# Round 0's keys and values by seven products, and the block sums made at step 1

**Trace summary.** One profiled execution on the slowest core, in us unless ns is written; L12 is line 12 of the kernel. 1 busy time (PEld: TensorE's weight loads), 2 busy tenths in 40 slices (PEclk: granted clock), 3 DMA queues, 4 the chain that ended last, 5 costly groups with the idle time before them and its releaser, 6 DMA issues.

```text
span 2489.1 us, 28466 instructions
## 1 busy us (share of the span) xinstructions
PE 2470.9 (99%) x11304; PEld 2046.3 (82%) x11304; DVE 2086.8 (84%) x1705; ACT 1511.9 (61%) x1440; POOL 101.8 (4%) x95
## 2 busy tenths in 40 slices
PE   8999999999999999999999999999999999999998
PEld 7888888888888888888888888888888888888887
DVE  6877667899889999879788657777799999999997
ACT  6545555566666666665565555444566776666766
POOL 0000000000000000000000000000000000000000
PEclk9999999999999999999999999999999999999999
DMA  8445446677777777775545646456557777777775
GB/s 280 162 166 204 141 164 203 198 240 235 237 240 235 238 237 239 214 248 182 173 161 185 230 153 220 168 187 237 170 187 236 230 233 230 233 230 230 231 248 163
DMA packets 261956, 522.48 MB, mean 210 GB/s; under 512 B 8976, under 2 KB 9104, under 8 KB 261568
## 3 DMA queue, kind: packets, MB, share of 16 engines
q1 hardware_dynamic: 238496, 473.05, 55.2%
q0 software_dynamic: 22752, 46.55, 10.2%
q10 hardware_dynamic: 576, 1.05, 0.1%
HBM read 476.57 MB, written 2.10 MB: 192 GB/s over the span
## 4 chain that ended last, share of the span: by engine, by line
PE 95%; DVE 2%; ACT 1%; DMA 1%; issue 1%; SPq 0%; DVEq 0%; ACTq 0%
PE acc L829 22%; PE acc L833 22%; PE acc L831 22%; PE misc L829 5%; PE misc L833 5%; PE misc L831 5%; PE misc L874 1%; PE acc L846 1%; PE acc L842 1%; PE acc L844 1%; PE misc L882 1%; PE misc L842 1%; PE misc L846 1%; PE misc L844 1%; DVE w_lo L1866 1%
## 5 line engine op out<-in xcount | busy, mean ns | idle before, releaser
L1866 DVE TENSOR_TENSOR w_lo<-w_raw,w_hi 128x2048 fp32r<-128x2048 f32 (+1 forms) x472 | 1056.9, 2251 | 154.9 <-ACT w_hi L1344 153.6
L1344 ACT ACTIVATE w_hi<-w_raw 128x2048 fp32r<-128x2048 f32 (+1 forms) x472 | 890.6, 1890 | 339.2 <-PE acc L833 224.6
L829 PE MATMUL acc<-w_hi,xt_hi 128*128 128x512 f32 x1164 | 461.1, 396 | 2.4 <-ACT u_b L1347 1.0
L833 PE MATMUL acc<-w_hi,xt_lo 128*128 128x512 f32 x1164 | 453.9, 390 | 0.0
L831 PE MATMUL acc<-w_lo,xt_hi 128*128 128x512 f32 x1164 | 453.1, 389 | 0.0
L829 PEld LDWEIGHTS acc<-w_hi,xt_hi 128*128 128x128 f32 x1164 | 218.7, 188 | 48.8 <-issue 2.1
L833 PEld LDWEIGHTS acc<-w_hi,xt_lo 128*128 128x128 f32 x1164 | 218.5, 188 | 46.5
L831 PEld LDWEIGHTS acc<-w_lo,xt_hi 128*128 128x128 f32 x1164 | 218.9, 188 | 43.8
L1866 DVE TENSOR_TENSOR w_lo<-w_raw_more,w_hi 128x2048 fp32r<-128x2048 f32 (+1 forms) x99 | 221.8, 2241 | 30.6 <-ACT w_hi L1344 30.6
L1344 ACT ACTIVATE w_hi<-w_raw_more 128x2048 fp32r<-128x2048 f32 (+1 forms) x99 | 186.4, 1884 | 56.0 <-DVE w_raw_more L1842 14.9
L1846 DVE TENSOR_TENSOR w_raw<-w_raw 128x2048 f32<-128x2048 f32 x76 | 173.6, 2284 | 5.2 <-DMA w_raw<-in_w_in 5.1
(11 more groups left out here) (374 smaller groups left out, 4138.6 us busy)
## 6 DMA issues: line engine op xcount, KB each, us to landing
w_raw<-in_w_in SPq DMA_DIRECT2D x136, 1024.0 KB, 5.1
w_raw<-in_w_ffn_up SPq DMA_DIRECT2D x61, 1024.0 KB, 6.3
w_raw<-in_w_ffn_down SPq DMA_DIRECT2D x42, 1024.0 KB, 5.5
x<-staged POOLq DMA_DIRECT2D x80, 512.0 KB, 6.2
w_raw<-in_w_out SPq DMA_DIRECT2D x32, 1024.0 KB, 5.3
w_raw<-in_w_gate SPq DMA_DIRECT2D x32, 1024.0 KB, 6.5
w_raw<-in_w_down SPq DMA_DIRECT2D x32, 1024.0 KB, 7.2
w_raw<-in_w_up SPq DMA_DIRECT2D x27, 1024.0 KB, 5.2
```

The lines of the kernel that those rows point to most:

```text
L829: nc.tensor.matmul(bank, hi[:, j, :], w_hi[:, t % RING, j, :], start=first and j == 0, stop=False, skip_group_check=shared)
L833: end = nc.tensor.matmul(bank, lo[:, j, :], w_hi[:, t % RING, j, :], start=False, stop=last and j == C - 1, skip_group_check=shared)
L1344: nc.scalar.activation(w_hi[:, t % RING, rows], raw_tile(steps[t].slot)[:, rows], ACT.Copy).then_inc(hi_ready, 1)
L1866: nc.vector.tensor_tensor(w_lo[:, t % RING, rows], raw_tile(steps[t].slot)[:, rows], w_hi[:, t % RING, rows].bitcast(F32), ALU.subtract).t ...
```

**Timings so far.**

| | us |
|---|---|
| median of 3 runs (lowest, highest) | 2491.09 (2490.78, 2491.16) |
| the profiled execution's own time | 2490.94 |
| its span, first to last instruction | 2489.1 |
| TensorE busy | 2470.9 |
| VectorE busy | 2086.8 |
| ScalarE busy | 1511.9 |

**Reference program.**

```python
h = rmsnorm(x, norm_attn[l])
proj = h @ w_in[l]                       # 2048 x 6144
qa, ka, va, qb, kb, vb = jnp.split(proj, splits, axis=-1)
qa = rope(qa...); ka = rope(ka...)       # rotary on the first 32 of 128 dims of a head
ya = dilated_attention(qa, ka, va)       # 8 heads of 128
```

**Modification.** Round 0 keeps its plain q (steps 0 to 3) and takes v and k as one unit behind it, in the first order (steps 4 to 14): P1 G2 P5 U2 P3 P6 U3 P7 G3 P2 P4, where B11, G2, G3 are tiles of v and B12, U2, U3 tiles of k. Alpha stands in bank 3 of `misc`. k is complete at P7 (step 11), gets its rotary there, and is transposed after P2 (step 13); v is complete at P4 (step 14). Round 1 starts at step 15 in place of 12. The block sums are made at step 1, their upper part at step 2, the rest at step 3.

```diff
 def round_order(r):
+    if r == 0:
+        return tiles_of("q") + pair_order(("round", 0))
...
+UNITS["round", 0] = Unit(1, 2, 3)
...
 def turn_steps(r):
+    if r == 0:
+        return ROUND_T[0] + 6, STEP[("round", 0), "P2"]
...
 def rope_step(r, j):
+    if (r, j) == (0, 1):
+        return STEP[("round", r), "P7"]
...
     def block_round(r, weight):
-        if r not in UNIT_ROUNDS:
+        if r == 0:
+            project(weight, cols[:1])
+            with_products(pair_order(("round", r)), weight, cols[2], weight, cols[1])
+        elif r not in UNIT_ROUNDS:
...
     def next_pair(stage, first):
+        if r == 0:
+            group((*stage, 0), first)
+            return unit(stage, 1 - first)
...
     def pair_results(stage):
+        if r == 0:
+            return v1, stage1_k
...
         for r in range(4):
-            if r in UNIT_ROUNDS:
+            if r == 0:
+                project(ROUND_T[0], ("round", 0, 0), 0, after=small_pieces, between=lambda: xt_piece(0, 1))
+                pair_of_columns(("round", 0), small_pieces)
+            elif r in UNIT_ROUNDS:
                 unit_round(r, small_pieces)
             else:
-                block_round(r, 0 if r == 0 else None, 3)
+                block_round(r, 3)
...
-                    if (plain or KIND[r] == "R") and t == ROUND_T[r] + 4 * j + 3:
+                    if (plain or KIND[r] == "R") and (r, j) != (0, 1) and t == ROUND_T[r] + 4 * j + 3:
...
-            if ROUNDS_1 and t == 5:
+            if ROUNDS_1 and t == 2:
                 s_hi_piece("rounds1", sa_hi, sa_sum)
...
-            if ROUNDS_1 and t == 4:
+            if ROUNDS_1 and t == 1:
                 s_sums("rounds1", 0, a_sum_early, sa_sum)
-            if ROUNDS_1 and t == 6:
+            if ROUNDS_1 and t == 3:
                 s_lo_piece("rounds1", sa_lo, sa_hi, sa_sum)
```

More of the change, by code:

```diff
@@ L1137, in _, with block_round @@
             nc.tensor.transpose(acc[:, 0, 0, 0:P], ident[:, :], ident[:, :])
-        def block_round(r, phase, groups):
+        def block_round(r, groups):
             for g in range(groups):
-                project(ROUND_T[r] + 4 * g, ("round", r, g), phase if g == 0 else None, after=small_pieces,
-                        between=(lambda: xt_piece(0, 1)) if (r, g) == (0, 0) else None)
+                project(ROUND_T[r] + 4 * g, ("round", r, g), after=small_pieces)
         def unit_round(r, after):
@@ L1514, in a_free @@
                     act.wait_ge(merged_turned, r)
+                elif r == 0:
+                    pass
                 elif KIND[r] == "R":
@@ L1528, in b_free @@
                     act.wait_ge(merged_ready, r)
-                elif KIND[r] != "R":
+                elif KIND[r] != "R" and r:
                     act.wait_ge(stage_turned, 2 * r)
@@ L1546, in projections @@
                         copy(dst[:, 0:2, :], misc[:, 0, :].rearrange("p (a b) -> p a b", a=2)).then_inc(drained[0], 1)
-                if (plain or KIND[r] != "R") and t == (ROUND_T[r] + 11 if plain else STEP[("round", r), "v3"]):
+                if r and (plain or KIND[r] != "R") and t == (ROUND_T[r] + 11 if plain else STEP[("round", r), "v3"]):
                     read_group(t, ("round", r, 2), v1 if r < 4 else v2, rs)
```

**Estimate beforehand.** TensorE was taken as the bound, busy 99%. Waits of 13.8 us, +0.5 for restarts and -2.73 for fewer matmuls gave +11.5 us: 2502.4 profiled, 2502.6 us median; own range 2500 to 2504.5, wider range 2497.5 to 2506.

**After the run.** Run time stayed within half a per cent, up by 0.46%.

The changed kernel takes **2501.58 us** (median of 5 runs, 2501.31 to 2504.17) against 2491.00 beside it (5 runs, 2490.58 to 2491.16): a ratio of 1.0046, with a 95% interval of 1.0035 to 1.0056. It is slower by some 10.6 us. The profiled execution took 2501.53, its span is 2499.7, which is 10.6 more than before.

The account below looks back on a forecast made before the run.

Parts of the forecast that it names:

- TensorE's saving, -2.73: k and v in round 0 cost 180 matmuls instead of 192, one step of one block less: -2.73 us.
- VectorE's load: Three more splits, four weight sums and five reads put 18.9 us on VectorE, against 11.3 us to spare.
- First wait, 3.3: After P1 in round 0, TensorE waits 3.3 us for split 5, behind the moved block sums and P5's weight sum.
- Second wait, 6.0: Before P5 in round 0, TensorE waits 6.0 us, from 48.3, for the rest of the block sums.
- rival 1: The clock falls in the last wait, so round 1's P1 runs at half speed: +2.5 us, 2505.0; chance 0.14.
- each longer wait is paid for twice: By the skill's throttling rule, each of the two longer TensorE waits costs double; the sum would be 2505.
- The waits of 0.5 at U2 and 0.8 at G3: In round 0, TensorE waits 0.5 us for ScalarE's read of P5 and 0.8 us for split 12.
- B21's landing, 5.9: The tile for P4's weight sum, asked for at 68.1, lets the sum start 5.9 us later (5.1 to 6.2).
- Last wait, 3.2: Round 1's P1 waits 3.2 us for VectorE's copy of k out of bank 1, starting at 93.6.
- Behind that, nothing: After round 1's P1, the old pace returns at no cost; without plain-tile cover, up to 1 us more.
- Rival 2, VectorE catches up: Only the first two waits count and P1 starts when P4 ends: +6.8 us, 2497.9; chance 0.12.
- Rival 3, the cover holds: TensorE never waits in the changed rounds, so the 2.73 us gain stays: 2488.4; chance 0.05.

Follow-up runs that it names:

- Experiment 2: Changed kernel without the five VectorE instructions making the early block sums; a GpSimd constant stands in their place: 2498.30 us, ratio 1.0032.
- experiment 4: Changed kernel with 28 unread transposes ahead of G2 and 40 ahead of P5 in round 0, keeping TensorE busy: 2504.07 us, ratio 1.0057.
- experiment 5: Changed kernel with k's second half copied by ScalarE and the 28 and 40 unread transposes ahead of G2 and P5: 2500.76 us, ratio 1.0041.
- experiment 8: Changed kernel with rest of sums before split 6, k's copy on ScalarE, split 5 before P5's weight sum, ScalarE reading P5 earlier: 2498.96 us.
- experiment 6: Changed kernel with the rest of the block sums at the head of step 3, ahead of split 6: 2502.25 us, ratio 1.0045.
- experiment 3: Changed kernel with the second half of transposed k copied by ScalarE instead of VectorE: 2500.57 us, ratio 1.0040.
- experiment 7: Changed kernel with the rest of the sums ahead of split 6 and k's second half copied by ScalarE: 2498.39 us, ratio 1.0033.
- experiment 9: Changed kernel with the five block-sum instructions on GpSimd instead of VectorE: 2501.36 us, ratio 1.0043.

**Why the prediction was right, and where it was not.**

- **TensorE's saving, -2.73.** Right: twelve matmuls less.
- **VectorE's load.** Right: 18.8 us against 18.9, and it was the cause. Experiment 2 takes five adds away and gains 4.3 in spans and 3.3 in medians; experiments 4 and 5 speed TensorE up early and gain nothing. What the three splits more and the four weight sums cost one by one, no run shows.
- **First wait, 3.3.** It was 3.18.
- **Second wait, 6.0.** This step failed in size: 4.5. VectorE's piece stood where it was forecast (52.09 for 52.02), but TensorE came to it at 49.93 in place of 48.3. The reason is the lower clock. The sum left it out, and rival 1 expected it only from the second wait on; it fell in the first already. The Trainium skill, "TensorE: Matmul & The Clock Gate", Part 1, calls the throttled state the default; the 0.50 behind these two waits agrees with that. The prediction's further step, that each longer wait is paid for twice, was not borne out at the end time: a slow TensorE shortened the next wait, and experiment 5 shows the cost to be nothing.
- **The waits of 0.5 at U2 and 0.8 at G3.** Neither is there. TensorE left P5 at 59.6, forecast 57.2, and so was late enough for both. With the clock up (experiment 4) U2's shows as 0.3.
- **B21's landing, 5.9.** This term was mis-sized: from asking at 68.20 to the sum at 73.29 are 5.1 us, the lower end that was kept for the range. That makes the copy of k 0.7 us earlier, and with it all of the difference at P1 (92.88 against 93.6). Of the nine kernels with the unit seven took 5.1 to 5.2 there, experiment 8 took 5.7 and experiment 6 took 6.3, just above the range: the figure carried over from round 2 was too long for most.
- **Last wait, 3.2.** The mechanism was right (P1 waits for the copy of k, experiment 3 removes it), the size 1.4: the copy was 0.7 us earlier, TensorE 1.1 us later.
- **Behind that, nothing.** Right: the scores are 10.9 us later, the end 10.6, and P6 stands at 107.52, 14.6 behind P1.
- **Rival 1, the clock.** Its mechanism was real but not in this kernel's own profiled execution. The prediction's reason, a late TensorE shortens that very wait, held; experiments 4 and 6, in which TensorE was not late, show the fall ahead of P1. Its price was 1.4 us by the scores of experiments 4 and 6, not 2.5; the medians of experiment 4 are 2.5 apart, so for its other runs the price is open. The changed kernel's runs spread to 2504.17. The last wait falling on the lower clock in some of them would explain it, and experiments 3 and 5, without that wait, spread by only 1.1 and 1.2 us. But experiment 7 has no such wait either and spreads by 3.8, so it stays open.
- **Rival 2, VectorE catches up.** Refuted: B21 came as early as its range allowed, and P1 still waited. VectorE's idle time ahead of the sum did not go: 2.1 us here, of which 1.21 for TensorE, and 2.31 for B21 alone in experiment 4, where TensorE was not late.
- **Rival 3, the cover holds.** Refuted; even without the sums (experiment 2) the unit costs 6.3 us.

Against 2502.6 the kernel measured 2501.58: the waits came out 4.7 us smaller than summed, the clock took 4.0 that the sum did not have. These two are not independent errors. A slow TensorE came later to what VectorE had ready and so waited less. The time followed from VectorE's list with its own waits in it (3.36 us for ScalarE, 2.1 ahead of B21's sum), and there only B21 was off.

One of the prediction's own signs of being wrong was met: TensorE's new idle time before 95 us is 9.1 us, under the 10 it named. The sign took the waits for the loss; the missing part was slow matmuls, 4.0 us, in the waits' place. The other two signs were not met.

Not tried: another buffer for B21's load, so that it could be asked for earlier, and weight sums made off VectorE.

**What to carry to other kernels.**

Where an engine runs beside the bound with little to spare, carry its list forward piece by piece with start times; its share of busy time (84% before and after) does not show what a stretch of 51 us has to spare. Then look for idle time in that engine's own list, since only what comes out there comes off the end: a wait that is taken from the bounding engine alone moves on to its next one, and can even put a fall of the clock where nothing hides it. Saving 2.7 us on the engine that bounds is no gain where it costs 19 us on the one that feeds it and 11 are free.

**What the runs showed that was not expected.**

- The granted clock was at 0.50 behind waits of 3.2 and 4.5 us in the changed kernel, and behind 3.0 and 2.9 us in experiments 4 and 6, but at 1.00 all through P1 behind the wait of 2.92 us in experiment 9, as its windows show. Waits of nearly the same length can go either way. Nor need the fall come with the wait: in experiment 3, behind a wait of 3.25 us, G2's first matmuls, from 42.86 on, started every 0.23 us, and the slow ones, every 0.43, came at 43.84, with TensorE busy again.

```profile
92.00:94.00 2.00, 2.00 (x10) 1.62 (x10) 2.00 (x2) 0.00 (x0) 0.00 (x0) 1.00 0.00 0
```

- At the lower level a 128x512 matmul started every 0.43 us, at the full one every 0.23.
- GpSimd's add of 128x2048 took 4.72 us, and VectorE's split beside it took 6.03 in place of 2.28.
- A 1 MB load in the same place of the order took 5.1 us from asking to use here, 6.2 in round 2, and from 5.1 to 6.3 in round 0 of the experiments.
